# The tail of a one-core decoder layer: where the last small projection runs, and when the first token block is finished

## The edit

`project_late(1)` moves from behind `scatter_last()` to behind the last product of the last item, ahead of the wait for the evicted product. The norm of block 0 is formed on ScalarE behind sq1, ahead of gate2, with a load of a function table on either side. VectorE scales both halves of block 0 there, each in one instruction (`scaled`), ahead of the steps of gate2. SyncE stores block 0 first. Behind gate4 only block 1 is left.

```diff
-        TPE_STEPS = ["s0", "s1", "pl1", "t00", "t01", "t10", "gate0", "t11", "gate1", "gate2", "gate3", "gate4"]
+        TPE_STEPS = ["pl1", "s0", "s1", "t00", "t01", "t10", "gate0", "t11", "gate1", "gate2", "gate3", "gate4"]
...
+            sp.wait_ge(s_tdve, tdve_at["out00"])
+            store(0, 0)
+            sp.wait_ge(s_tdve, tdve_at["out01"])
+            store(0, 1)
             sp.wait_ge(s_tact, tact_at["out10"])
             store(1, 0)
             sp.wait_ge(s_tdve, tdve_at["out11"])
             store(1, 1)
-            sp.wait_ge(s_tact, tact_at["out01"])
-            store(0, 1)
-            sp.wait_ge(s_tdve, tdve_at["out00"])
-            store(0, 0)
             sp.wait_ge(s_out, 16 * 4)
...
                 product(i, odd, 5, 4, act_of, False)
+                if last:
+                    project_late(1)
...
             scatter_last()
-            project_late(1)
...
             squared(1, 0, 512, 1024)
+            act.preload_act_table_set("natural_log_exp_and_others")
+            act.wait_ge(s_tdve, tdve_at["part0"])
+            act.wait_ge(s_tact, tact_at["sq1"])
+            root("A", col[:, 14:15], col[:, 21:22], col[:, 18:19])
+            act.preload_act_table_set("sigmoid_and_others")
             gated(2, 1, 0, 512, 1, 0)
...
             gated(4, 1, 768, 1024, 4, 0)
             act.preload_act_table_set("natural_log_exp_and_others")
-            act.wait_ge(s_tdve, tdve_at["part0"])
-            fin_t(act.activation(col[:, 14:15], col[:, 21:22], ACT.Ln, bias=col[:, 18:19], scale=1.0 / D), "lnA")
             act.wait_ge(s_tdve, tdve_at["sq4"])
-            fin_t(act.activation(col[:, 15:16], col[:, 24:25], ACT.Ln, bias=col[:, 19:20], scale=1.0 / D), "lnB")
-            act.wait_ge(s_tact, tact_at["lnB"])
-            fin_t(act.activation(col[:, 14:16], col[:, 14:16], ACT.Exp, scale=-0.5), "rstdB")
+            root("B", col[:, 15:16], col[:, 24:25], col[:, 19:20])
             act.wait_ge(s_tact, tact_at["rstdB"])
             act.wait_ge(s_tdve, tdve_at["gain10"])
             fin_t(act.activation(xs[:, 1, 0:PW], xs[:, 1, 0:PW], ACT.Copy, scale=col[:, 15:16]), "out10")
-            fin_t(act.activation(xs[:, 0, PW:D], xs[:, 0, PW:D], ACT.Copy, scale=col[:, 14:15]), "out01")
...
             fin_t(v.tensor_scalar(col[:, 18:19], col[:, 20:21], 1.0 / D, EPS, ALU.mult, ALU.add), "part0")
+            v.wait_ge(s_gf, 16)
+            v.wait_ge(s_tact, tact_at["rstdA"])
+            scaled(0, 0, "out00")
+            scaled(0, 1, "out01")
             gated(2, 1, 0, 512)
-            v.wait_ge(s_gf, 16)
-            v.wait_ge(s_tact, tact_at["sq1"])
-            apply_gain(0, 1, "gain01")
             gated(3, 1, 512, 768)
...
             scaled(1, 1, "out11")
-            scaled(0, 0, "out00")
```

More of the change, by code:

```diff
@@ L298, in fox_rwkv7_moe_ple @@
         dve_at, act_at = value(DVE_STEPS), value(ACT_STEPS)
-        TPE_STEPS = ["s0", "s1", "pl1", "t00", "t01", "t10", "gate0", "t11", "gate1", "gate2", "gate3", "gate4"]
+        TPE_STEPS = ["pl1", "s0", "s1", "t00", "t01", "t10", "gate0", "t11", "gate1", "gate2", "gate3", "gate4"]
         TDVE_STEPS = ["x300", "x301", "hT00", "x310", "x311", "hT10", "half0", "half1",
-                      "gp0", "x40", "gp1", "x41", "part0", "gp2", "x42", "gain01", "gp3", "x43", "gain10", "sum1", "part1",
-                      "gp4", "x44", "sq4", "out11", "out00"]
+                      "gp0", "x40", "gp1", "x41", "part0", "out00", "out01", "gp2", "x42", "gp3", "x43", "gain10", "sum1", "part1",
+                      "gp4", "x44", "sq4", "out11"]
         TACT_STEPS = ["hT01", "sq00", "sq01", "ln0", "rstd0", "hT11", "sq10", "sq11", "ln1", "rstd1", "gate0", "sq0",
-                      "gate1", "sq1", "gate2", "sq2", "gate3", "sq3", "gate4", "lnA", "lnB", "rstdB", "out10", "out01"]
+                      "gate1", "sq1", "lnA", "rstdA", "gate2", "sq2", "gate3", "sq3", "gate4", "lnB", "rstdB", "out10"]
         tpe_at, tdve_at, tact_at = value(TPE_STEPS), value(TDVE_STEPS), value(TACT_STEPS)
```

## What the kernel has to compute

```python
x = x + moe_ffn(rmsnorm(x, moe_norm), w_router, b_router, w_gu, b_gu, w_down, b_down)
gate = jax.nn.sigmoid(rmsnorm(x, ple_norm) @ w_ple_gate)      # (256,1024) @ (1024,1024)
x = x + gate * (p @ w_ple_proj)                               # (256,256) @ (256,1024)
return rmsnorm(x, final_norm)
```

## The kernel as it stood

| | before |
|---|---|
| median of 3 runs | 1198.6 us (1197.23 to 1200.29) |
| profiled execution, its own time | 1198.85 us |
| profiled execution, span | 1197.1 us |
| granted TensorE clock, mean | 0.997 |
| TensorE busy | 1139.1 us, 95% |
| VectorE busy | 282.5 us, 24% |
| ScalarE busy | 170.9 us, 14% |
| chain that ended last | DMA 43%, PE 40% |

### One profiled run, no edit

The page is one execution under the profiler, slowest core; times in us unless marked ns, Lnnn a source line. Parts: engine busy times, 40 slices in busy tenths (PEclk is TensorE's granted clock), DMA queues, the critical chain, the costliest instruction groups (busy, mean ns, idle before and its releaser), DMA issues.

```text
span 1197.1 us, 16918 instructions
## 1 busy us (share of the span) xinstructions
PE 1139.1 (95%) x7060; PEld 482.6 (40%) x7060; DVE 282.5 (24%) x576; ACT 170.9 (14%) x317; POOL 0.2 (0%) x4
## 2 busy tenths in 40 slices
PE   7999999999999999999999999999999999999997
PEld 6888866533333333333333333333333332333334
DVE  2455635321111111112112111111111111111123
ACT  3323422211000000000110000000000000000014
POOL 0000000000000000000000000000000000000000
PEclk9999999999999999999999999999999999999999
DMA  9732125579999999999999999999999999999970
GB/s 372 320 141 73 38 107 212 228 297 400 428 428 427 428 429 429 429 429 428 429 428 428 429 429 428 427 429 429 429 429 428 429 428 429 429 429 429 425 312 36
DMA packets 32228, 434.90 MB, mean 363 GB/s; under 512 B 3840, under 2 KB 4096, under 8 KB 5952
## 3 DMA queue, kind: packets, MB, share of 16 engines
q1 hardware_dynamic: 32192, 434.37, 86.4%
HBM read 433.31 MB, written 1.05 MB: 363 GB/s over the span
## 4 chain that ended last, share of the span: by engine, by line
DMA 43%; PE 40%; ACT 0%; DVE 0%; issue 0%; SPq 0%; DVEq 0%
DMA ring<-in_we 42%; PE PS L855 27%; PE PS L940 2%; PE PS L703 2%; PE PS L817 2%; PE PS L832 2%; PE PS L869 1%; PE PS L824 1%; PE PS L899 0%; PE PS L753 0%; DMA hT<-in_wproj 0%; PE PS L879 0%; PE PS L759 0%; PE PS L498 0%; PE PS L840 0%
## 5 line engine op out<-in xcount | busy, mean ns | idle before, releaser
L855 PE MATMUL PS<-ring,FV 128*64 128x512 f32 x2304 | 515.4, 596 | 25.5 <-DMA ring<-in_we 25.5
L855 PEld LDWEIGHTS PS<-ring,FV 128*64 128x64 f32 x2304 | 158.1, 137 | 364.0 <-issue 302.7
L855 PE MATMUL PS<-B,FV 128*64 128x512 f32 x768 | 174.0, 595 | 9.4 <-DMA B<-in_we 8.7
L855 PEld LDWEIGHTS PS<-B,FV 128*64 128x64 f32 x768 | 53.0, 137 | 114.4 <-issue 98.6
L486 PE MATMUL PS<-hT,ring 128*128 128x256 f32 x416 | 93.0, 382 | 0.8 <-ACT hT L993 0.6
L486 PEld LDWEIGHTS PS<-hT,ring 128*128 128x128 f32 x416 | 78.1, 190 | 12.2 <-ACT hT L993 0.8
L1474 DVE TENSOR_SCALAR rz<-con,lora 64x64 f32<-64x64 f32 x30 | 7.4, 247 | 306.1 <-PE PS L855 306.1
L1556 DVE TENSOR_SCALAR hT<-PS 128x512 f32<-128x512 f32 x32 | 22.1, 692 | 185.1 <-PE PS L855 185.1
L1247 DVE TENSOR_TENSOR FV<-PS,prm 128x512 f32<-128x512 f32 x32 | 22.1, 692 | 183.8 <-PE PS L824 183.8
L817 PE MATMUL PS<-xq,rz 128*64 128x512 f32 x256 | 62.0, 605 | 0.0
L1152 ACT ACTIVATE FV<-PS 128x512 f32<-128x512 f32 x32 | 19.1, 597 | 297.8 <-PE PS L899 297.8
(11 more groups left out here) (266 smaller groups left out, 675.3 us busy)
## 6 DMA issues: line engine op xcount, KB each, us to landing
ring<-in_we SPq DMA_DIRECT2D x144, 2048.0 KB, 23.9
B<-in_we SPq DMA_DIRECT2D x48, 2048.0 KB, 29.3
ring<-in_wz SPq DMA_DIRECT2D x7, 2048.0 KB, 22.8
ring<-in_wo SPq DMA_DIRECT2D x2, 2048.0 KB, 8.1
ring<-in_wgate SPq DMA_DIRECT2D x2, 2048.0 KB, 38.8
xq<-in_x SPq DMA_DIRECT2D x2, 512.0 KB, 5.3
ring<-in_wz SPq DMA_DIRECT2D x1, 1024.0 KB, 8.5
xq<-in_x SPq DMA_DIRECT2D x1, 1024.0 KB, 4.8
```

The lines of the kernel that those rows point to most:

```text
L855: mm = pe.matmul(PS[64 * h:64 * h + 64, bank_, :], lhs(4 * (q % 2) + k), w[:, k, h, :], start=(first and k == 0), stop=(q % 2 == 1 and k = ...
```

## On the chip

The edit hardly moved the run time (-0.21%).

| | before | after |
|---|---|---|
| median, runs | 1200.13 us, 22 | 1197.64 us, 22 |
| lowest to highest | 1196.67 to 1203.58 us | 1194.45 to 1199.65 us |
| ratio, 95% interval | | 0.9979 (0.9972 to 0.9987) |
| profiled execution, its own time | 1198.85 us | 1197.98 us |
| profiled execution, span | 1197.1 us | 1196.2 us |

The kernel became faster by 0.21%. By the ratio that is 2.5 us, with an interval from 1.6 to 3.4 us. The effect is smaller than the spread of either kernel's runs, so two single executions cannot be compared by their spans: the last product ends 1.1 us later in the profiled execution after than in the one before. What can be compared is the distance from one fixed point. I take the start of the last eviction, the instruction in which ScalarE copies the last product out of PSUM, TensorE's result memory.

What follows compares the result with a forecast made beforehand. One chain was taken to set the end: TensorE from last product through gate, then eviction, norm, scaling and store. 1198.6 - 0.9 (front end) - 0.9 (store issues) - 0.3 (fewer bytes) = 1196.5 us, range 1194.8 to 1198.4.

Steps and rivals of the forecast that it cites:

- The front end: From last product to gate: projection moved into TensorE's eviction wait, scatter some 0.6 us late, gate's multiplication 0.9 us earlier.
- The middle: ScalarE ahead of gate2: two table loads, logarithm and exponential, about 3.2 us, fit 3.66 us idle; VectorE's scalings fit; nothing moves.
- The rear end: Final stores: block 1's last is second in the row, not fourth, 0.9 us less; perhaps 0.3 more from half the bytes.
- The logarithm taken out behind gate4: At the rear end: it hid behind a wait for VectorE, so removing it gives nothing.
- The strongest way to the other side: Scatter costs 0.6 us, transposes return nothing, the end hangs on a store's latency, ScalarE's detour pushes gate2: 1199.6 us.
- either case: The forecast and its strongest way to the other side; both put the scatter's delay at 0.6 us.

## Afterwards

### Why the prediction was right

The kernel before waits at the end of its last product for the eviction, scatters the product onto the tokens, and only then does the last small projection (`project_late(1)`); it stores all four quarters of the output at the very end. Times in the tail are counted here from the start of the last eviction, in which ScalarE copies the last product out of PSUM, since whole executions differ by more than the change is worth.

The main cause of the measured outcome is that two of the four output stores, half a megabyte, no longer stand at the end. That gives 1.39 of the 2.02 us found in the traces. With everything else of the change in place and only these two stores held back to the end, the tail from the first late store to the end took 4.48 us, the same as in the kernel before, against 3.09 with the change. The other 0.6 us come from the projection. The prediction said 1196.5 us, a gain of 2.1 us; the measured median is 1197.64 beside 1200.13, a ratio of 0.9979 (0.9972 to 0.9987), or 2.5 us, with an interval from 1.6 to 3.4 us that holds the traces' 2.02.

**The starting value.** The forecast counted down from a median of three runs, 1198.6 us. Over 22 runs the same kernel's median is 1200.13. That alone put the forecast time 1.5 us too low and had nothing to do with the change. The time came out 1.1 us above the forecast; the gain was better placed than the time.

**The front end: 0.9 us forecast, 0.61 measured.** The mechanism held: the projection left the place between scatter and transposes and went into TensorE's wait for the eviction. The size missed, at the step that the scatter would come "some 0.6 us late". It came 1.15 us late. The step does not follow from its own two numbers: a projection that needs about 1.8 us in a wait of 0.70 us leaves 1.1 us over, not 0.6, and no row was given for the rest. In the trace its first matmul starts 0.12 us ahead of the eviction, and the scatter starts 1.92 us behind that matmul. Without the projection in front of it, the scatter starts 0.65 us behind the eviction, so the wait holds 0.77 of the 1.92 us. What is returned behind the scatter was also somewhat larger than thought, 1.75 us where about 1.5 had been taken. Now the multiplication that opens the gate starts 0.10 us behind VectorE's two additions (1.42 us in all), so VectorE sets this stretch. With the projection left out altogether it still took 2.68 us from the scatter to the multiplication, while the scatter fell back to 0.65 us and the last sigmoid came 1.76 us ahead of the kernel before. So the projection still costs 1.15 us in its new place.

**The middle: nothing moves. Right.** Two table loads of 1.28 us, a logarithm and an exponential run from 1179.27 to 1182.39, 3.12 us against the 3.2 forecast, in ScalarE's idle time of 3.66 us ahead of the first gate piece of block 1; 0.51 us of it are left. With block 0 finished early and the projection left where it was, the last sigmoid stood at 34.59 us behind the last eviction, the same as in the kernel before. The Trainium skill, page "ScalarE: Activation LUTs", section "What ACT_TABLE_LOAD costs", gives 1283 ns for the load and about 1380 ns of drain with it, 2.66 us for each switch. The trace agrees with the load alone. An estimate by that page puts two switches and the two small activations (0.49 us) at 5.8 us, which would have overrun the idle time by 2.1 us; here no drain appears, as the load starts 0.01 us behind the instruction before it and the next activation 0.02 us behind the load, and the measurement decides.

**The rear end: 1.2 us forecast, 1.39 measured.** The forecast put 0.9 of it down to two issues of 0.45 us and 0.3 to fewer bytes under way. The size came out near, but the mechanism behind its larger term was wrong: a store's place in the row of issues is not what costs. With the four stores' megabyte at the end in three issues and not four, the last issue was over 0.51 us sooner, and yet the end came only 0.06 us sooner behind the first issue. The DMA view shows data without a gap from the first byte to the last, at some 380 GB/s, at which 0.52 MB take about 1.4 us; all of the 1.39 us is there. A store of 256 KB needs about 0.7 us to move, more than the 0.45 us of an issue, so the bytes set the end. The Trainium skill, page "DMA: Bandwidth & Descriptors", section "Anatomy of one DMA — SWDGE (gpsimd) path", gives a fixed 2.0 us and the bytes at 436 GB/s, for one transfer issued another way than here. The estimate by it is 4.4 us for the megabyte and 3.2 us for half of it; the traces have 4.48 and 3.09.

**The logarithm taken out behind gate4 gives nothing. Right.** The last sigmoid and the first late store lie 3.28 us apart before and 3.26 after. The forecast's reason holds too: with that logarithm gone, the one left waits 0.17 us for VectorE's sum of squares.

**The strongest way to the other side** had the late scatter cost its share with nothing returned, the end hang on the latency of one store, and the detour delay gate2. None of the three happened. The scatter was indeed later, and by more than either case had assumed, but the 1.75 us returned outweighed it. The two errors of size, 0.3 us too much in front and 0.2 too little behind, nearly cancel, which is why the sum of 2.1 us came so near the 2.02 of the traces. That closeness is luck.

### What to carry to other kernels

Work moved into a wait is worth only what the wait holds: here 0.77 of 1.92 us fitted, and the rest delayed what stood behind the wait. At the end of a kernel count the bytes of the stores that are still to go, at the rate the trace shows, before counting issues; output that is ready early should leave early, if idle time of the engines pays for it. An effect of 0.2% is found by distances from a fixed instruction near the change, which repeated here to 0.02 us for compute, while whole executions spread over 5 us and more.

### What the runs showed of the hardware that I had not expected

Most of the spread between the seven profiled executions arises in one short stretch far from the change. Between two of them the last evictions stood 4.8 us apart, and a fixed issue of a DMA near 276 us of the span already stood 5.0 us apart. Of these 5.0 us, 1.4 were there at an issue near 222 us (222.87 and 221.47), and 3.6 came in the 25 us behind it. SyncE's timeline and the rows by stretch, of the kernel with the stores held back and of the one with block 0 in one store (columns: stretch, its length, busy time of TensorE, its weight loads, VectorE, ScalarE and GpSimd, granted clock, DMA share, GB/s):

```profile
247.45 25.40 SPq L387 DMA_DIRECT2D ring<-in_we  x6
278.20 0.33 SPq L391 DMA_DIRECT2D LZ<-in_wproj  x1
...
220.00:230.00 10.00, 10.00 (x51) 6.45 (x49) 3.73 (x11) 3.58 (x11) 0.00 (x0) 1.00 0.58 219
230.00:240.00 10.00, 9.03 (x30) 4.19 (x29) 4.07 (x24) 1.36 (x5) 0.00 (x0) 0.66 0.61 254
```

```profile
242.46 25.40 SPq L387 DMA_DIRECT2D ring<-in_we  x6
273.21 0.33 SPq L391 DMA_DIRECT2D LZ<-in_wproj  x1
...
220.00:230.00 10.00, 10.00 (x60) 7.27 (x58) 3.36 (x11) 2.91 (x8) 0.00 (x0) 1.00 0.77 292
230.00:240.00 10.00, 8.83 (x38) 3.31 (x39) 5.88 (x29) 3.49 (x6) 0.00 (x0) 1.00 0.43 182
```

Both execute the same instructions there. In one the granted clock averages 0.66 over ten microseconds, so TensorE runs for part of them at the lower level (1.2 GHz), in the other it stays at 1.00 (2.4 GHz). An estimate from that mean: if TensorE's work fills the stretch, 0.66 costs 3.4 us, near the 3.6 us found and more than this whole change is worth. The other traces go the same way. From the issue near 222 us to the one near 245 us it took 21.0 us in the two executions with a clock of 1.00 in that stretch, 22.6 to 23.4 us in the three with 0.83, and 23.9 and 24.6 us in the two with 0.67 and 0.66.

What TensorE did just before was much the same each time: busy without a gap from 220 to 230 us, at the end with a run of 128x32 matmuls (32 from 226.7 to 230.6 us in the kernel before). In the kernel before the clock fell while TensorE then waited 0.57 us for a transfer. In the kernel after it stood at 0.50 by 230 us, with TensorE still in the small matmuls and no such wait. So the wait is not needed for the fall. What decides whether the clock falls there was not tried.
